# Value projection of an mLSTM moved between the groups of an attention, and the mLSTM recurrence reordered over three numerator banks

**Profile.** The page is one execution under the profiler, slowest core; times in us unless marked ns, Lnnn a source line. Parts: engine busy times, 40 slices in busy tenths (PEclk is TensorE's granted clock), DMA queues, the critical chain, the costliest instruction groups (busy, mean ns, idle before and its releaser), DMA issues.

```text
span 1034.2 us, 17590 instructions; the slowest of 8 cores (1028.1 to 1034.2 us)
## 1 busy us (share of the span) xinstructions
PE 918.8 (89%) x6070; PEld 469.6 (45%) x6070; DVE 567.4 (55%) x758; ACT 525.5 (51%) x849; POOL 296.8 (29%) x283
## 2 busy tenths in 40 slices
PE   1569999998989768965995999999999999999997
PEld 0224447776744343443443444444444444444443
DVE  6445541211128586866787577777777777122222
ACT  1134439999955564554797454545444544211111
POOL 5000002210004652472365244444444332100000
PEclk9969999999989898988998999999999999999999
DMA  9976009882005101043685255444322221242331
GB/s 185 184 173 133 1 10 141 114 126 41 3 21 128 26 2 26 16 63 80 210 236 188 41 82 82 71 67 77 61 37 35 42 42 46 78 139 90 116 123 61
DMA packets 36164, 87.85 MB, mean 85 GB/s; under 512 B 3696, under 2 KB 3984, under 8 KB 35824
## 3 DMA queue, kind: packets, MB, share of 16 engines
q0 software_dynamic: 21456, 41.59, 26.5%
q1 hardware_dynamic: 14624, 45.15, 13.4%
HBM read 111.12 MB, written 16.79 MB: 124 GB/s over the span
## 4 chain that ended last, share of the span: by engine, by line
PE 73%; DMA 7%; ACT 6%; DVE 6%; issue 5%; POOL 2%; DVEq 0%; ACTq 0%; POOLq 0%; SPq 0%
PE ps L1356 30%; PE ps L1432 15%; PE ps L440 6%; PE ps L849 6%; DMA sb_wa<-wada 4%; PE ps L347 3%; PE ps L355 3%; PE ps L457 3%; PE ps L861 3%; DMA sb_OT<-xT 2%; DVE sb_Ym L1141 1%; ACT sb_jkC L1270 1%; PE ps L1259 1%; ACT sb_jkC L1278 1%; DMA sb_FW<-wtv 1%
## 5 line engine op out<-in xcount | busy, mean ns | idle before, releaser
L1356 PE MATMUL ps<-sb_BIGA,sb_AR 128*128 128x512 bf16 x1408 | 305.7, 380 | 0.0
L1389 DVE SCALAR_TENSOR_TENSOR sb_AR<-ps,sb_smalls,sb_AR 128x1024 f32<-128x1024 f32 (+2 forms) x176 | 225.8, 1283 | 87.7 <-ACT sb_AR L1365 78.5
L1356 PEld LDWEIGHTS ps<-sb_BIGA,sb_AR 128*128 128x128 bf16 x1408 | 138.2, 98 | 167.2 <-issue 2.2
L1365 ACT ACTIVATE sb_AR<-ps,sb_smalls 128x1024 f32<-128x1024 f32 x88 | 106.0, 1204 | 158.8 <-PE ps L1356 158.8
L1432 PE MATMUL ps<-sb_wd,sb_G 128*128 128x512 bf16 x704 | 152.1, 379 | 0.0
L521 ACT ACTIVATE sb_ptf<-ps 128x512 bf16<-128x512 f32 (+1 forms) x288 | 135.6, 788 | 4.2 <-PE ps L440 2.9
L1343 POOL TENSOR_TENSOR sb_G<-sb_AR 128x2048 bf16<-128x2048 f32 x22 | 99.7, 4531 | 71.1 <-DVE sb_AR L1389 71.1
L1432 PEld LDWEIGHTS ps<-sb_wd,sb_G 128*128 128x128 bf16 x704 | 68.9, 98 | 83.1
L440 PE MATMUL ps<-sb_AR,sb_KZ 128*128 128x512 bf16 (+1 forms) x320 | 105.0, 348 | 1.2 <-ACT sb_VA L517 0.9
L457 PE MATMUL ps<-sb_VA,sb_ptf 128*128 128x65 bf16 x1088 | 80.0, 193 | 3.1 <-issue 2.6
L1468 DVE SCALAR_TENSOR_TENSOR sb_BIGA<-ps,sb_ssE,sb_BCE 128x1024 f32<-128x1024 f32 x16 | 20.5, 1284 | 109.8 <-ACT sb_ssE L1461 109.8
(11 more groups left out here) (176 smaller groups left out, 1108.7 us busy)
## 6 DMA issues: line engine op xcount, KB each, us to landing
sb_AR<-wup POOLq DMA_DIRECT2D x44, 256.0 KB, 3.8
sb_wa<-wada POOLq DMA_DIRECT2D x36, 256.0 KB, 5.0
sb_OT<-xT SPq DMA_DIRECT2D x4, 2048.0 KB, 18.5
sb_xtC<-x SPq DMA_DIRECT2D x16, 512.0 KB, 5.9
x1s<-sb_x1C SPq DMA_DIRECT2D x16, 512.0 KB, 6.8
sb_BIGA<-x1s SPq DMA_DIRECT2D x16, 512.0 KB, 4.3
out<-sb_BIGA SPq DMA_DIRECT2D x16, 512.0 KB, 2.9
sb_FW<-wfm POOLq DMA_DIRECT2D x24, 256.0 KB, 5.8
```

Source lines behind the costliest of these rows:

```text
L1356: ii = pe.matmul(PS[4 * (w % 2) + blk], W[w % 4][:, kc * 128:(kc + 1) * 128], hblk(kc, blk), start=(kc == 0), stop=(kc == 7))
L1365: act.activation(ACC[w % 3][:, hf * 1024:(hf + 1) * 1024], PSALL[:, o + hf * 1024: o + (hf + 1) * 1024], AF.Identity, bias=smalls[:, C_FCB ...
L1389: dve.scalar_tensor_tensor(ACC[w % 3][:, lo:hi], PSALL[:, o + lo - sh: o + hi - sh], smalls[:, C_FCW + ch * 3 + tap: C_FCW + ch * 3 + tap ...
```

**Timings so far.**

| | before |
|---|---|
| median of 3 runs | 1034.22 us (1033.68 to 1035.98) |
| profiled execution, its own time | 1035.78 us |
| span of its slowest core | 1034.2 us |
| TensorE busy | 918.8 us, 89% |
| VectorE busy | 567.4 us, 55% |
| ScalarE busy | 525.5 us, 51% |
| GpSimd busy | 296.8 us, 29% |
| attention, 157 to 296 us: TensorE, ScalarE busy | 130.78, 133.77 us |
| chunks of the first half, 353.6 to 386.5 us: VectorE, GpSimd busy | 28.06, 22.39 us of 32.90 |
| chunks of the second half, 445.3 to 485 us: VectorE, GpSimd busy | 31.87, 23.88 us of 39.70 |

**Computes.**

```python
mod = jax.nn.silu(c) @ w_ada[l] + b_ada[l]
h = rmsnorm(x, g_pre_mix[l]) * (1.0 + sc1) + sh1
z = h @ w_in[l]
fq, fk, fv, ff, mq, mk, mv, mi, mf, mo = jnp.split(z, cuts, axis=-1)
fox_o = fox_attention(fq, fk, fv, log_sigmoid(ff + bg))      # causal softmax attention
mqk = jax.nn.silu(causal_dwconv(concatenate([mq, mk]), mlstm_conv_w, mlstm_conv_b))
m_h = mlstm_chunkwise(mq_c, mk_c, mv, i_pre, f_pre)
# in each chunk, with a state C, n carried from chunk to chunk:
#   qk  = (q k^T) * w_intra
#   num = qk v + w_inter * (C q);  den = sum(qk) + w_inter * (n q)
#   h   = num / max(|den|, exp(-m));  C = decay * C + sum(wg v k);  n likewise
mlstm_o = sigmoid(mo) * rmsnorm_per_head(m_h) * g_mlstm_head
mix = concatenate([fox_o, mlstm_o]) @ w_out
```

**Change tried.** The value projection (16 tiles of 8 matmuls) leaves the mLSTM stage. Its 128 matmuls are put one at a time behind attention groups, from group 16 on, into bank 7; VectorE copies each tile to the upper half of `OT`. The modulation's columns move from bank 7 to bank 6, beside the transposes, and their slots avoid the groups just after a transpose. The weights of values and output gate are loaded in two parts, the first ahead of the modulation's weights. In the recurrence the numerator goes round three banks (4, 5, 0), the denominator lies in bank 2, the state products and the next chunk's scores are issued ahead of the numerator, the column of ones comes from a constant, and GpSimd scales the values straight from `OT`, with a small operation of its own for the fifth column of each head.

```diff
             s_bcw = sem("dma_bc_out")
+            s_mvp = sem("pe_v_tile")
+            s_mv = sem("dve_v_tile")
+            def vm(t):
+                return AP(OT, 16384, 8192 + t * 128, [[2048, 4], [1, 128]])
+            def vm_head(t, h):
+                return OT[:, 8192 + h * 2048 + t * 128: 8192 + h * 2048 + (t + 1) * 128]
...
-                MOD_BLOCK = next(b for b in range(len(blocks)) if last_group[b] > 157)
-                MOD_ROWS_GROUP = last_group[MOD_BLOCK] + 4
-                def mod_due(g):
-                    return g % 5 == 1 and g // 5 < 32
+                transpose_groups = [last_group[2 * n + 1] + 2 for n in range(15)]
+                mod_groups = []
+                for g in range(1, len(groups)):
+                    if len(mod_groups) < 32 and g >= 1 + 5 * len(mod_groups) and not any(0 <= g - tg < 4 for tg in transpose_groups):
+                        mod_groups.append(g)
+                mod_slot = {g: 16 + m for m, g in enumerate(mod_groups)}
+                MOD_END = mod_groups[-1]
+                MOD_ROWS_GROUP = MOD_END + 6
+                v_groups = [g for g in range(16, len(groups)) if g not in mod_slot
+                            and g % 5 in ((2, 4) if g < 160 else (0, 2, 4))][:128]
+                v_slot = {g: m for m, g in enumerate(v_groups)}
+                def transposed(g):
+                    return sum(tg < g for tg in transpose_groups)
...
                     pool.wait_ge(s_gps, 4)
+                    pool_wtm(0)
+                    for s in range(20, 48):
+                        pool_mod(s)
                     for n in range(4):
                         pool_wm(n)
-                    for s in range(20, 48):
-                        pool_mod(s)
-                    pool.dma_start(out=WTM, in_=d_wtm).then_inc(s_wtm, 16)
+                    pool_wtm(1)
+                def pool_wtm(i):
+                    pool.dma_start(out=AP(FW, 12416, i * 512, [[1024, 8], [1, 512]]),
+                                   in_=d_wtm.rearrange("p (k c) -> p k c", c=1024)[:, :, i * 512:(i + 1) * 512]).then_inc(s_wtm[i], 16)
...
                         pe_pv(g)
-                        if mod_due(g):
-                            pe_mod(16 + g // 5, 7)
+                        if g in mod_slot:
+                            if transposed(g):
+                                pe.wait_ge(s_ota, transposed(g))
+                            pe_mod(mod_slot[g], 6)
+                        if g in v_slot:
+                            pe_v_step(v_slot[g])
                         if g == MOD_ROWS_GROUP:
...
+                def pe_v_step(m):
+                    t, kc = m // 8, m % 8
+                    if m == 0:
+                        pe.wait_ge(s_wtm[0], 16)
+                    if kc == 0 and t:
+                        pe.wait_ge(s_mv, t)
+                    i = pe.matmul(PS[7], BIGA[:, kc * 2048 + t * 128: kc * 2048 + (t + 1) * 128],
+                                  WTM[:, kc * 1024: kc * 1024 + 512], start=(kc == 0), stop=(kc == 7),
+                                  skip_group_check=True)
+                    if kc == 7:
+                        i.then_inc(s_mvp, 1)
...
+                def dve_v(t):
+                    dve.wait_ge(s_mvp, t + 1)
+                    dve.tensor_copy(vm(t), PS[7].rearrange("p (h l) -> p h l", h=4)).then_inc(s_mv, 1)
...
+                def num_bank(c):
+                    return (4, 5, 0)[c % 3]
                 def ncol(c, h):
-                    return PS[4 + c % 2][:, h * 128:(h + 1) * 128]
+                    return PS[num_bank(c)][:, h * 128:(h + 1) * 128]
...
-                DEN = PS[6][:, 384:388]
+                DEN = PS[2][:, 384:388]
...
                 def pool_vw(c):
-                    pool.wait_ge(s_mv, c + 1)
                     if c >= 2:
                         pool.wait_ge(s_dl, c - 1)
-                    pool.tensor_tensor(h129(VW[c % 2][:]), h129(V[c % 3][:]), bc4(GE, 256, WGN + c * 4, 129),
+                    pool.tensor_copy(AP(VW[c % 2], 516, 128, [[129, 4], [1, 1]]),
+                                     bc4(GE, 256, WGN + c * 4, 1)).then_inc(s_vw, 1)
+                    pool.tensor_tensor(AP(VW[c % 2], 516, 0, [[129, 4], [1, 128]]), vm(c), bc4(GE, 256, WGN + c * 4, 128),
                                        ALU.mult).then_inc(s_vw, 1)
...
                     if n == 8:
-                        pe.wait_ge(s_mv, 8)
+                        pe.wait_ge(s_ym, 4 * 6)
                         pe.wait_ge(s_p, 8)
                     if n == 9:
+                        pe.wait_ge(s_dn, 8)
                         pe.wait_ge(s_kt, 8)
...
                         pe.wait_ge(s_mtap, tapcum(c0 + 7))
-                        pe_v(c0)
-                        pe_v(c0 + 1)
                         pe.wait_ge(s_qk, 8 * (half + 1))
...
                         for c in range(c0, c0 + 8):
-                            pe.wait_ge(s_p, c + 1)
-                            pe.wait_ge(s_mv, c + 1)
-                            if c >= 2:
-                                pe.wait_ge(s_ym, 4 * (c - 1))
-                            if c:
-                                pe.wait_ge(s_ct, c)
-                                pe.wait_ge(s_dn, c)
-                                pe.wait_ge(s_cb2, c)
-                            else:
-                                pe.wait_ge(s_cinit, 8)
-                            for h in range(4):
-                                p_h, q_h = P[c % 2][:, h * 128:(h + 1) * 128], QKm[:, h * 2048 + c * 128: h * 2048 + (c + 1) * 128]
-                                v_h, c_h = V[c % 3][:, h * 129:(h + 1) * 129], CB[(c + 1) % 2][:, h * 129:(h + 1) * 129]
-                                pe.matmul(ncol(c, h), p_h, v_h[:, 0:128], start=True, stop=False, skip_group_check=True)
-                                pe.matmul(DEN[:, h:h + 1], p_h, v_h[:, 128:129], start=True, stop=False, skip_group_check=True)
-                                pe.matmul(ncol(c, h), q_h, c_h[:, 0:128], start=False, stop=True, skip_group_check=True)
-                                i = pe.matmul(DEN[:, h:h + 1], q_h, c_h[:, 128:129], start=False, stop=True,
-                                              skip_group_check=True)
-                            i.then_inc(s_pv, 1)
                             if c < 15:
                                 pe.wait_ge(s_kt, c + 1)
-                                pe.wait_ge(s_vw, c + 1)
+                                pe.wait_ge(s_vw, 2 * (c + 1))
+                                if c:
+                                    pe.wait_ge(s_ct, c)
                                 for h in range(4):
...
                                 i.then_inc(s_dl, 1)
+                            else:
+                                pe.wait_ge(s_kt, 16)
+                            pe.wait_ge(s_p, c + 1)
                             if c + 1 < c0 + 8:
                                 pe_s(c + 1)
+                            if c >= 3:
+                                pe.wait_ge(s_ym, 4 * (c - 2))
+                            if c:
+                                pe.wait_ge(s_dn, c)
+                                pe.wait_ge(s_cb2, c)
+                            else:
+                                pe.wait_ge(s_cinit, 5)
+                            for h in range(4):
+                                p_h, q_h = P[c % 2][:, h * 128:(h + 1) * 128], QKm[:, h * 2048 + c * 128: h * 2048 + (c + 1) * 128]
+                                c_h = CB[(c + 1) % 2][:, h * 129:(h + 1) * 129]
+                                pe.matmul(ncol(c, h), p_h, vm_head(c, h), start=True, stop=False, skip_group_check=True)
+                                pe.matmul(DEN[:, h:h + 1], p_h, ones_b[:, 0:1], start=True, stop=False, skip_group_check=True)
+                                pe.matmul(ncol(c, h), q_h, c_h[:, 0:128], start=False, stop=True, skip_group_check=True)
+                                i = pe.matmul(DEN[:, h:h + 1], q_h, c_h[:, 128:129], start=False, stop=True,
+                                              skip_group_check=True)
+                            i.then_inc(s_pv, 1)
+                            if c + 1 < c0 + 8:
                                 pe_kt(c + 1)
...
                                 pe_yt(c - 2)
-                            if c + 2 < c0 + 8:
-                                pe_v(c + 2)
                         pe_yt(c0 + 6)
...
                         pe.wait_ge(s_kt, c)
+                        pe.wait_ge(s_dn, c)
                     for h in range(4):
...
-                def act_v(c):
-                    act.wait_ge(s_mvp, c + 1)
-                    if c >= 3:
-                        act.wait_ge(s_dl, c - 2)
-                    act.activation(AP(V[c % 3], 516, 0, [[129, 4], [1, 128]]), h4(PS[0]), AF.Copy).then_inc(s_mv, 1)
...
                         act_tanh(c0 + 7)
-                        act_v(c0)
-                        act_v(c0 + 1)
                         act_silu(c0 + 7)
```

(55 more changed lines are left out.)

**Estimate beforehand.** The prediction took ScalarE to pace the attention, with TensorE brought to about its time or above, and VectorE almost gapless in the recurrence. 1034.2 + 6 (attention) - 4.7 (halves' heads) - 4.5 (recurrence) = 1031.0 us, range 1022 to 1040.

**Outcome.** Slower: a run takes 1.5% more time than it did.

The changed kernel takes 1049.94 us (median of 4 runs, 1048.23 to 1050.61), against 1034.74 us before: slower by 1.51% (ratio 1.0151, interval 1.0132 to 1.0170). The forecast was 1031 us, with 1022 to 1040 as its range. In some executions the cores of one die or of both run slower at a lower granted clock; the times and ratios here are of the others, and a ratio is worked out by itself, so that it can differ by 0.1% from the quotient of two medians. The profiled execution took 1050.61 us; its slowest core spans 1049.0 us.

A forecast was written before the change was run, and what follows sets the result against it.

The forecast's parts named there:

- ScalarE set the attention's pace before: Attention: 285 exponentials keep ScalarE busy for 134.4 us of the 139 us shown, idle 3.4 us.
- TensorE would need 135 to 143 us with the added matmuls: Attention: 128 matmuls add 27.7 us to TensorE's some 115 us with gaps; charged 6 us, between 1 and 12.
- The heads of the halves give back 4.7 us: Start of each mLSTM half: the last SiLU no longer waits behind two value tiles; 2.9 us back, then some 1.8 us.
- The recurrence gives 4.5 us: mLSTM chunks: 0.2 us a chunk in the first half, about 1.5 us more at each half's first and last chunks.
- The third numerator bank buys little: Recurrence: VectorE runs almost without a gap, 4.3 us a chunk, so the bank gives 0.2 us a chunk in the first half.

**Why the prediction was wrong.**

Main cause: the attention had room for little more than half of the value projection's 27.7 us of matmuls, and TensorE waited there for the first weights. The attention grew from 139.2 to 157.0 us, 17.8 us, where 6 us were forecast; the whole kernel lost 15.2 us. With the value matmuls cut from 512 to 64 columns and begun at group 32 instead of 16 the attention took 140.2 us in the profiled execution and the kernel 1036.5 us. The forecast of 1031.0 us missed by 18.9 us: 11.8 us of it lie in the attention, and 5.9 us in the mLSTM, which was to give back 9.2 us and gave 3.3.

- **ScalarE set the attention's pace before: right.** Its idle time was 3.4 us. Once the added columns and the late start are taken away it is 3.9 us again.
- **TensorE would need 135 to 143 us with the added matmuls, "about ScalarE's time or above it", and 6 us were charged: this is the step that failed.** With the wait for weights gone and all columns kept the attention still took 151.2 us, 12 us over before. So of 27.7 us added (an estimate, 128 matmuls at 0.216 us) 15.7 us were hidden. The mean over the attention was the wrong measure. In that kernel the first 139 exponentials, where the groups had no value matmul or mostly two in five had one, took 67.6 us against 65.3 us before. The other 149, nearly all with three in five, took 80.4 us against 70.8 us before. Narrowing the matmuls to 64 columns at the same places took these 149 to 72.1 us, so it is their columns and not their places that cost. That the density of the later part was above what the groups leave free, and that an even spread would have cost less, is argued from this and was not tried.
- **The weights' landing was left out of the sum.** On the slowest core their load was issued at 153.0 us, ahead of the other loads, and landed 15.2 us later; TensorE reached the first value matmul 5.5 us before that, and on the other cores 0.9 to 5.8 us before. Beginning the value matmuls 16 groups later, with most of the modulation's slots moved back too, brought the attention from 157.0 to 151.2 us and the kernel from 1049.9 to 1041.8 us. In-order TensorE held back scores that did not need these weights.
- **The heads of the halves give back 4.7 us: right in kind, low in size.** From the first projection matmul to VectorE's first masking of scores (`dve_p`) the first half went from 55.4 to 51.2 us (medians) and the second from 54.4 to 52.2 us, 6.4 us together. The two value tiles that stood between the end of the taps and the last SiLU make 2.8 and 1.4 us of it: the SiLU started 2.92 and 2.45 us behind the taps' end before, and 0.09 and 1.03 us after. The 1.8 us forecast for the second half were too many. More lies in the first 16 projection matmuls of the first half. Before they took 5.3 to 6.4 us on seven cores, partly at TensorE's lower clock level (1.2 GHz), and 3.6 us on the eighth; after they took 3.6 us at full clock on four cores and 5.3 us on the other four.
- **The recurrence gives 4.5 us: wrong, and in sign. Its fourteen steps from chunk to chunk lost 3.5 us,** and what follows the last chunk's masked scores gave back 0.7 us in the first half and nothing in the second. The forecast saw that VectorE's small operation ended just behind one of GpSimd's, and took that as a fixed cost. It is a cost that depends on where GpSimd's operations lie. Before, GpSimd's scaling of a value tile waited for ScalarE's copy of that tile, and in this gap of 0.36 us VectorE's next small operation, 0.16 us, ran. With the values ready since the attention the gap closed, and the operation waited out the scaling: 1.02 us. A chunk of the first half went from 4.32 to 4.78 us, 3.2 us in seven; in the second half, where GpSimd also issues loads, from 4.57 to 4.61 us, 0.3 us. Making GpSimd wait for VectorE's two small operations brought 4.37 us a chunk and some 3 us of the kernel (ratio 1.0118 instead of 1.0151), at the same granted clock of 0.50.
- **"The third numerator bank buys little": right.** With the old order and two banks, values still from the attention, the kernel took 1049.6 us, the changed kernel 1049.9. This holds beside VectorE's and GpSimd's pace of these kernels; the bank alone was not tried.

Which operations of VectorE stand still here follows a pattern. The three small ones on 128x4 elements (L1146, L1148 and L1153) read two operands from SBUF. Where they are stretched, up to 1.05 us, they end with a GpSimd operation, nearly always 0.01 to 0.03 us behind it. The reduction with one SBUF operand kept its 0.67 to 0.69 us while GpSimd worked beside it. The Trainium skill says in "SBUF — State Buffer", section "Who interferes with whom", that a VectorE instruction with two SBUF inputs contends with a GpSimd instruction that reads SBUF, and that one with at most one such input, outside the 2-port modes, does not; it calls the shared ports an exclusive lock. This trace agrees with it: 1.02 us against 0.16 us for the same operation.

The idea behind the change is in the Trainium skill too, "Perfetto Trace Analysis", section "Optimization Strategy": where regimes have different limiting engines, interleaving them may help. Here no run that keeps all the work shows a gain from it. The attention could hide a part, 15.7 of the 27.7 us with the later start, but the recurrence was not limited by what was taken out of it: the 1.9 us of matmuls a chunk lay beside VectorE's path, and no chunk time fell below that of the kernel before (4.37 against 4.32 us at best).

**What to carry to other kernels.**

Work moved into a stage costs what exceeds the stage's room stretch by stretch, and not on average. Price each stretch at its own density, and set it against what the work cost where it stood, which may be nothing. Before an in-order engine gets a first instruction of a new kind, look up when its data land. And where VectorE and GpSimd alternate in SBUF, a wait that looks idle can be the gap in which the other's small operations run; taking it away can cost more than it held.

**What the runs showed of the hardware.**

A wait added to GpSimd made a chunk 0.41 us and the kernel some 3 us faster: VectorE's operation on 128x4 elements took 0.16 instead of 1.02 us.

TensorE's granted clock in the first half's chunks fell from 0.93 to 0.50, the lower of its two levels, once the eight 512-column matmuls a chunk were gone. This cost the chunks little or nothing: with GpSimd's wait added a chunk took 4.37 us at 0.50, against 4.32 us at 0.93 before. At the edge of a stage the clock does matter. The first projections on core 0, before (16 matmuls in two rows, 6.2 us) and then after (16 in 3.6 us):

```profile
291.26 3.15 PE L849 MATMUL ps<-sb_BIGA,sb_FW 128*128 128x512 bf16 x7 [0.83 <-DVEq L111]
294.62 2.82 PE L849 MATMUL ps<-sb_BIGA,sb_FW 128*128 128x512 bf16 x8 [0.22 <-issue]
```

```profile
309.50 3.61 PE L902 MATMUL ps<-sb_BIGA,sb_FW 128*128 128x512 bf16 x16 [0.84 <-DVEq L111]
```

In both kernels TensorE idles 0.83 or 0.84 us just ahead of them, and the granted clock in them is 0.54 and 1.00. Four of the changed kernel's cores took 5.3 us for the same 16 matmuls, and one core of the kernel before took 3.6 us, with no work that differs from the others'; what decides between them was not tested. One of the first 16 records is missing in the rows of before.
